# Fp16 gating intermediates, layer norm by activations per group, rearranged first loads and VectorE work among the sums

### Which function is being tuned?

```python
D_MODEL = 1024; BATCH = 8; SEQ = 4096
Q_BLOCK = 128; EPS = 1e-6   # 8 heads x 64, 8 groups x 64, SGU_CHUNK 128

def spatial_gating(u, v, ln_g, ln_b, w_s, b_s):
    mu = jnp.mean(vf, axis=-1, keepdims=True)          # vf: v in float32, per group of 64
    var = jnp.mean(jnp.square(vf - mu), axis=-1, keepdims=True)
    vn = (vf - mu) * lax.rsqrt(var + EPS) * ln_g + ln_b
    mixed = jnp.einsum('gts,bnsgc->bntgc', w_masked, vn) + b_s
    return u * mixed

def reference(...):
    h = rmsnorm(x, norm_g)
    proj = jnp.einsum('bsd,de->bse', h, w_in)
    q, k, v, z_a, u_b, v_b, z_b, g_a, g_b = jnp.split(proj, pts, axis=-1)
    y_a = stick_breaking_attention(q, k, v) * jax.nn.silu(z_a)
    # per head: w[t, s] = sigmoid(z[t, s]) * prod over s < j < t of (1 - sigmoid(z[t, j])), s < t
    y_b = spatial_gating(jax.nn.gelu(u_b), jax.nn.gelu(v_b), ...) * jax.nn.silu(z_b)
    p_a = jnp.einsum('bse,ed->bsd', y_a, w_up_a)
    p_b = jnp.einsum('bse,ed->bsd', y_b, w_up_b)
    merged = jax.nn.sigmoid(g_a) * p_a + jax.nn.sigmoid(g_b) * p_b
    x = x + jnp.einsum('bsd,de->bse', merged, w_out)
    return rmsnorm(x, final_norm_g)
```

### What does the change do?

The gating's intermediates (the GELU buffers `xv`, `wq` and `tm`, the last also holding the halves of the merge) become fp16, and the squares for the variance get buffers of their own (`lsq`). The layer norm's two VectorE passes per block (`ln_c`, `ln_vn`) go; instead ScalarE applies scale and bias with one activation per group of 64 columns, 8 per block (`act_vn`), and VectorE makes the bias (`ln_nb`) and one more small mean. The first x blocks are all issued at the start, the first weights are loaded in eight pieces of 256 columns after two x blocks have landed, each waited for where it is first read, and the later casts start four blocks later. At a `c` tick, TensorE may run ahead in the filler as far as banks are emptied by VectorE alone, and VectorE empties them there ahead of its scaling of the products.

```diff
-    xv = [uview(40 * KB + 2 * KB * i, 2 * KB, F32) for i in range(4)]
+    xv = [uview(40 * KB + KB * i, KB, F16) for i in range(4)]
...
-    tm = [uview(62 * KB + 2 * KB * i, 2 * KB, F32) for i in range(4)]
-    wq = [uview(70 * KB + 2 * KB * i, 2 * KB, F32) for i in range(2)]
+    tm = [uview(62 * KB + KB * i, KB, F16) for i in range(4)]
+    lsq = [uview(66 * KB + 2 * KB * i, 2 * KB, F32) for i in range(2)]
+    wq = [uview(70 * KB + KB * i, KB, F16) for i in range(2)]
...
+        def among_sums(self, cols):
+            last = reach(cols)
+            while self.due is not None and (self.due[0] <= cols or (self.due[1] is not None and self.due[1] < last)):
                 self.due = next(self.gen, None)
...
+    def strict(x):
+        return x[0] in ("T", "dv", "vl", "s") or (x[2] == 0 and x[0] in ("mm", "v", "pa", "pb", "o"))
+    def dve_alone(x, cols):
+        if x[0] in ("pa", "pb"):
+            return x[2] > 0 and END[NO["g" + x[0][1], x[1], x[2]]] <= cols
+        return x[0] == "gb" or (x[0] == "ga" and x[2] > 1)
+    REACH = {}
+    def reach(cols):
+        if cols not in REACH:
+            r = r0 = len([c for c in END if c <= cols])
+            while r < NO["pa", NT - 1, 0] and (START[r] <= cols or (not strict(FILLS[r]) and all(
+                    dve_alone(FILLS[f], cols) and not by_act(*FILLS[r - 3]) for f in range(r0, r - 2)))):
+                r += 1
+            REACH[cols] = r
+        return REACH[cols]
...
-        start = START[r] + (END[r] - START[r]) * part // 2
-        waits = x[0] in ("T", "dv", "vl", "s") or (x[2] == 0 and x[0] in ("mm", "v", "pa", "pb", "o"))
-        return start, start if waits or r < 3 or r >= NO["pa", NT - 1, 0] else END[r - 3]
+        return START[r] + (END[r] - START[r]) * part // 2, r
...
-        for blk in range(4):
-            e.dma_start(out=x0[blk], in_=x_d[blk * 128:(blk + 1) * 128, :]).then_inc(d_x1[blk % 2], 16)
-            if blk == 0:
-                e.dma_start(out=c32, in_=cst_d).then_inc(d_cst, 16)
-                e.dma_start(out=g1, in_=g1_d).then_inc(d_g1, 16)
-            if blk % 2 == 1:
-                e.wait_ge(d_x1[0], 16 * (blk // 2 + 1))
-                e.wait_ge(d_x1[1], 16 * (blk // 2 + 1))
-        e.wait_ge(d_w1a, 16 * 8)
+        sp_x1(e, 0)
+        e.dma_start(out=c32, in_=cst_d).then_inc(d_cst, 16)
+        sp_x1(e, 1)
+        e.dma_start(out=g1, in_=g1_d).then_inc(d_g1, 16)
+        for blk in range(2, 6):
+            sp_x1(e, blk)
+        e.wait_ge(d_w1[7], 16)
         e.dma_start(out=ws32, in_=wsT_d).then_inc(d_ws, 16)
...
-        sp_x1(e, 4)
-        sp_x1(e, 5)
...
-                if t == 0 and m == 0:
-                    e.wait_ge(d_w1a, 16 * 8)
-                if t == 0 and m == 8:
-                    e.wait_ge(d_w1b, 16 * 8)
+                if t == 0 and m % 2 == 0 and m <= 12:
+                    for j in ((m // 2,) if m < 8 else (m // 2 + 2,) if m < 12 else (4, 5)):
+                        e.wait_ge(d_w1[j], 16)
...
-                e.wait_ge(v_ln, NLN * t + LN["vn", 3])
+                e.wait_ge(a_vn, 4 * t + 4)
...
-                    along.ahead(pace(r))
+                    along.among_sums(pace(r))
...
+                elif m == 2:
+                    act_vn(e, t, 0)
+                else:
+                    act_vn(e, t, 2)
...
+                elif m == 2:
+                    act_vn(e, t, 1)
+                elif m == 3:
+                    act_vn(e, t, 3)
...
-        if j in (6, 7):
-            e.wait_ge(v_ln, NLN * t + LN["s2", 3 if j == 6 else 2])
-        if t > 0 and j in (4, 5):
+        if t > 0 and j >= 4:
             e.wait_ge(v_m, 8 * t)
...
-    def lsq_buf(b):
-        return tm[3 - b % 2]
     def act_lsq(e, t, b):
         e.wait_ge(v_g, 8 * t + b + 1)
-        if b >= 2:
-            e.wait_ge(v_ln, NLN * t + LN["s2", b - 2])
-        elif t > 0:
-            e.wait_ge(v_m, 8 * t)
-        e.activation(out=lsq_buf(b), in_=xv[b], func=AF.Square).then_inc(a_lsq, 1)
+        if b >= 2 or t > 0:
+            e.wait_ge(v_ln, NLN * (t if b >= 2 else t - 1) + LN["s2", (b + 2) % 4])
+        e.activation(out=lsq[b % 2], in_=xv[b], func=AF.Square).then_inc(a_lsq, 1)
+    def act_vn(e, t, b):
+        e.wait_ge(v_ln, NLN * t + LN["nb", b // 2 * 2])
+        if t > 0:
+            e.wait_ge(a_os, 4 * t)
+        for g in range(8):
+            ins = e.activation(out=vn3[:, b, g * 64:(g + 1) * 64], in_=xv[b][:, g * 64:(g + 1) * 64], func=AF.Identity,
+                               scale=c_vr(b)[:, g:g + 1], bias=c_qq(b)[:, g:g + 1])
+        ins.then_inc(a_vn, 1)
...
-            yield at(due_of(x))
+            yield due_of(x), (NO[x] if dve_alone(x, START[NO[x]]) else None)
...
-                    ln_c(e, t, 0)
-                    ln_c(e, t, 1)
-                elif m == 2:
-                    ln_vn(e, t, 0)
-                    ln_c(e, t, 2)
-                    ln_c(e, t, 3)
...
+                    ln_nb(e, t, 0)
                 elif m == 2:
-                    ln_vn(e, t, 1)
-                elif m == 3:
-                    ln_vn(e, t, 2)
-                    ln_vn(e, t, 3)
+                    ln_nb(e, t, 2)
...
+        if t > 0:
+            e.wait_ge(a_vn, 4 * (t - 1) + b + 2)
+        e.tensor_scalar(out=c_s1(b, 2), in0=c_s1(b, 2), scalar1=1.0 / 64, scalar2=None, op0=ALU.mult).then_inc(v_ln, 1)
+        e.wait_ge(v_ln, n0 + LN["mu", b])
...
-        e.scalar_tensor_tensor(out=c_vr(b, 2), in0=c_s2(b, 2), scalar=64.0, in1=c_qq(b, 2), op0=ALU.mult,
+        e.scalar_tensor_tensor(out=c_vr(b, 2), in0=c_s2(b, 2), scalar=1.0 / 64, in1=c_qq(b, 2), op0=ALU.mult,
...
-    def ln_c(e, t, b):
-        e.scalar_tensor_tensor(out=g8(xv[b]), in0=g8(xv[b]), scalar=64.0,
-                               in1=c_s1(b).unsqueeze(2).to_broadcast([128, 8, 64]),
-                               op0=ALU.mult, op1=ALU.subtract).then_inc(v_ln, 1)
-    def ln_vn(e, t, b):
+        e.tensor_scalar(out=c_vr(b, 2), in0=c_vr(b, 2), scalar1=EPS, scalar2=None, op0=ALU.add).then_inc(v_ln, 1)
+    def ln_nb(e, t, b):
         e.wait_ge(g_vr, 2 * t + b // 2 + 1)
-        e.wait_ge(v_ln, NLN * t + LN["c", b])
-        if b == 0 and t > 0:
-            e.wait_ge(a_os, 4 * t)
-        e.tensor_tensor(out=g8(vn3[:, b, :]), in0=g8(xv[b]), in1=c_vr(b).unsqueeze(2).to_broadcast([128, 8, 64]),
-                        op=ALU.mult).then_inc(v_ln, 1)
+        e.scalar_tensor_tensor(out=c_qq(b, 2), in0=c_s1(b, 2), scalar=-1.0, in1=c_vr(b, 2), op0=ALU.mult,
+                               op1=ALU.mult).then_inc(v_ln, 1)
...
+            if r < NTK and ENT[r][0] == "c":
+                if ENT[r - 1][0] == "z":
+                    dve_pr(e, ENT[r - 1][1])
+                along.among_sums(pace(r))
...
-            if 0 < r <= NTK and ENT[r - 1][0] == "z":
+            if 0 < r < NTK and ENT[r - 1][0] == "z" and ENT[r][0] == "z":
                 dve_pr(e, ENT[r - 1][1])
...
-        for c in range(8):
-            e.dma_start(out=W1[:, c, 0:1024], in_=win_d[c * 128:(c + 1) * 128, 0:1024]).then_inc(d_w1a, 16)
-        for c in range(8):
-            e.dma_start(out=W1[:, c, 1024:2048], in_=win_d[c * 128:(c + 1) * 128, 1024:2048]).then_inc(d_w1b, 16)
         e.memset(tiny, 2.0 ** -25).then_inc(g_tiny, 1)
         e.memset(nh, -0.5).then_inc(g_nh, 1)
+        for blk in range(2):
+            e.wait_ge(d_x0[blk], 16)
+        for j in (0, 1, 2, 3, 6, 7, 4, 5):
+            e.dma_start(out=W1[:, :, 256 * j:256 * (j + 1)],
+                        in_=win_d[:, 256 * j:256 * (j + 1)].rearrange("(c p) n -> p c n", p=128)).then_inc(d_w1[j], 16)
...
-            while n < NWC * (blk - 3) // (NB - 4):
+            while n < NWC * (blk - 7) // (NB - 8):
```

More of the change, by code:

```diff
@@ L142, in sems @@
         return [sem("%s_%d" % (name, i)) for i in range(n)]
-    d_cst, d_g1, d_fg, d_lg, d_bs, d_ws, d_mk, d_w1a, d_w1b, d_wc = (
+    d_cst, d_g1, d_fg, d_lg, d_bs, d_ws, d_mk, d_wc = (
         sem("d_cst"), sem("d_g1"), sem("d_fg"), sem("d_lg"), sem("d_bs"), sem("d_ws"), sem("d_mk"),
-        sem("d_w1a"), sem("d_w1b"), sem("d_wc"))
+        sem("d_wc"))
+    d_w1 = sems("d_w1", 8)
     v_cst, g_nh, g_tiny, g_wsb, t_rsum, v_negb = (
@@ L151, in build_nc @@
     t_f, a_f, v_f = sem("t_f"), sem("a_f"), sem("v_f")
-    d_x1 = sems("d_x1", 2)
+    d_x0, d_x1 = sems("d_x0", 4), sems("d_x1", 2)
     a_ss, v_ts, g_rs, v_hb, a_zs = sem("a_ss"), sem("v_ts"), sem("g_rs"), sem("v_hb"), sem("a_zs")
@@ L165, in build_nc @@
         sem("g_vr"))
-    v_yb, v_m, v_os, a_os, g_or, v_fin = sem("v_yb"), sem("v_m"), sem("v_os"), sem("a_os"), sem("g_or"), sem("v_fin")
+    a_vn, v_yb, v_m, v_os, a_os, g_or, v_fin = sem("a_vn"), sem("v_yb"), sem("v_m"), sem("v_os"), sem("a_os"), sem("g_or"), sem("v_fin")
     def c_ss(blk):
@@ L390, in to @@
                 self.due = next(self.gen, None)
-        def ahead(self, cols):
-            while self.due is not None and self.due[1] <= cols:
+        def among_sums(self, cols):
+            last = reach(cols)
```

(47 more changed lines are left out.)

### What did one profiled run look like?

The page is one execution under the profiler, slowest core; times in us unless marked ns, Lnnn a source line. Parts: engine busy times, 40 slices in busy tenths (PEclk is TensorE's granted clock), DMA queues, the critical chain, the costliest instruction groups (busy, mean ns, idle before and its releaser), DMA issues.

```text
span 1909.0 us, 26282 instructions; the slowest of 8 cores (1893.2 to 1909.0 us)
## 1 busy us (share of the span) xinstructions
PE 1535.2 (80%) x7287; PEld 572.1 (30%) x7287; DVE 1231.6 (65%) x1617; ACT 1168.5 (61%) x1439; POOL 179.8 (9%) x172
## 2 busy tenths in 40 slices
PE   2679878889767788888879877887987887888676
PEld 1234323333222222232323322332332332333222
DVE  1334546666465955876786677588578768866944
ACT  1236657778577565866766576585667557666621
POOL 3111111101000100200110010011002001001100
PEclk9889889989888889898989898998999899899878
DMA  9987656654413323343423343343343233334213
GB/s 219 167 122 142 110 126 89 129 109 65 105 49 125 108 83 115 118 149 124 150 92 108 133 130 110 124 153 102 108 161 126 86 117 133 122 108 174 92 64 132
DMA packets 116876, 228.01 MB, mean 119 GB/s; under 512 B 49920, under 2 KB 80128, under 8 KB 109568
## 3 DMA queue, kind: packets, MB, share of 16 engines
q1 hardware_dynamic: 79536, 193.83, 32.4%
q0 software_dynamic: 37200, 32.51, 10.9%
HBM read 200.09 MB, written 53.48 MB: 133 GB/s over the span
## 4 chain that ended last, share of the span: by engine, by line
PE 55%; ACT 13%; issue 12%; DVE 11%; DMA 7%; DVEq 1%; ACTq 0%; POOL 0%; SPq 0%; POOLq 0%
PE ps L683 12%; PE ps L638 8%; PE lp L737 8%; PE ps L769 6%; PE ps L700 6%; PE ps L710 5%; PE lp L741 3%; ACT ring L912 3%; DMA dv_s<-U 3%; ACT X L928 2%; DVE ring L1191 2%; ACT L L922 2%; PE ps L641 2%; DMA U<-x 2%; PE ps L670 2%
## 5 line engine op out<-in xcount | busy, mean ns | idle before, releaser
L912 ACT ACTIVATE ring<-lp 128x1024 f16<-128x1024 f32 x576 | 586.6, 1029 | 465.7 <-PE lp L737 317.3
L1191 DVE TENSOR_TENSOR ring<-ring 128x1024 f16<-128x1024 f16 x500 | 343.9, 688 | 152.6 <-ACT ring L912 146.1
L1199 DVE TENSOR_TENSOR ring<-ring,X 128x4096 f16<-128x4096 f16 x144 | 329.1, 2287 | 144.9 <-ACT X L928 144.8
L737 PE MATMUL lp<-q,kT 64*128 64x512 bf16 x1152 | 260.6, 446 | 104.2 <-ACT ring L912 61.3
L683 PE MATMUL ps<-U 128*128 128x512 bf16 x1024 | 267.0, 403 | 20.0 <-DVE U L1048 8.3
L638 PE MATMUL ps<-U 128*128 128x512 bf16 x768 | 195.9, 399 | 19.6 <-DVE U L1102 9.4
L737 PEld LDWEIGHTS lp<-q,kT 64*128 64x128 bf16 x1152 | 81.2, 132 | 354.7 <-issue 353.7
L769 PE MATMUL ps<-ring,dvb 128*64 128x512 f16 x1152 | 175.2, 431 | 13.1 <-DVE ring L1199 12.9
L710 PE MATMUL ps<-U 128*128 128x512 bf16 x512 | 129.7, 398 | 28.7 <-DVE U L1170 28.7
L676 PE MATMUL ps<-U 128*128 128x512 bf16 x512 | 135.9, 409 | 20.4 <-DVE U L1048 18.6
L700 PE MATMUL ps<-U 128*128 128x512 bf16 x512 | 136.6, 403 | 8.7 <-DMA U<-y_s 6.4
(11 more groups left out here) (83 smaller groups left out, 1552.4 us busy)
## 6 DMA issues: line engine op xcount, KB each, us to landing
U<-w_s SPq DMA_DIRECT2D x64, 768.0 KB, 4.6
U<-w_s SPq DMA_DIRECT2D x40, 1024.0 KB, 6.9
U<-x SPq DMA_DIRECT2D x60, 512.0 KB, 8.3
out<-U POOLq DMA_DIRECT2D x32, 512.0 KB, 3.2
hT_s<-U SPq DMA_DIRECT2D x8, 1024.0 KB, 6.4
U<-hT_s SPq DMA_DIRECT2D x8, 1024.0 KB, 9.1
dvb<-dv_s SPq DMA_DIRECT2D x20, 256.0 KB, 4.8
dvb<-dv_s SPq DMA_DIRECT2D x36, 128.0 KB, 4.2
```

What stands on the lines that cost most here:

```text
L737: ins = e.matmul(ps[:, hh * 512:(hh + 1) * 512], lhsT=kT[HP[hh], p, base + i:base + 128 * G:G], rhs=qb[ch % 4][HP[hh], :], start=True, sto ...
L912: e.activation(out=ring[:, k % NRING, :], in_=ZP[TICK["z", k] % 2], func=AF.Sigmoid, scale=-0.125).then_inc(a_sig, 1)
L1191: e.tensor_tensor(out=ring[:, k % NRING, :], in0=ring[:, (k - 1) % NRING, :], in1=ring[:, k % NRING, :], op=ALU.mult).then_inc(v_pr, 1)
L1199: e.tensor_tensor(out=ring[:, k:k + 4, :], in0=ring[:, k:k + 4, :], in1=Xb[s % 4].unsqueeze(1).to_broadcast([128, 4, 1024]), op=ALU.mult). ...
```

### How fast was the old version?

| | before |
|---|---|
| time, median of 3 (lowest to highest) | 1912.19 us (1911.67 to 1927.36) |
| profiled execution: its own time / span of its slowest core | 1910.51 / 1909.0 us |
| busy: TensorE, VectorE, ScalarE | 1535.2, 1231.6, 1168.5 us (80, 65, 61% of the span) |
| first 24 us: TensorE busy, DMA moved | 1.01 us, 202 GB/s |
| 24 to 48 us | 10.28 us, 238 GB/s |
| 48 to 72 us | 21.90 us, 181 GB/s |
| 72 to 96 us | 10.13 us, 151 GB/s |
| 720 to 960 us: TensorE, VectorE, ScalarE busy | 204.07, 171.56, 166.31 us |

### What was predicted before the run?

It took DMA bytes to bound the head and neither VectorE nor ScalarE alone to set the end after it. From 1912 us it subtracted 25 at the head and 35 net after, giving 1852 us, range 1815 to 1890.

### Did it help?

The edit saved 0.8% of the run time.

The kernel after takes 1899.0 us against 1913.0 us before, as medians of 12 runs each; the ratio is 0.992, with a 95% interval from 0.990 to 0.994. In some executions the four cores of one die run at a lower granted clock and the time is some per cent longer, whatever the kernel; ratios, profiles and ranges of times here are of the others. The gain is 14 us where 60 were forecast, and 1899 lies above the range.

What follows compares the result with a forecast made beforehand.

Steps and rivals of the forecast that it cites:

- Neither engine sets the end alone: After the first score, VectorE and ScalarE each busy under three quarters of the time; gain is TensorE's waits, net 35 us.
- 77 us more ScalarE work: Layer norm on ScalarE: 256 activations of 64 columns, 2.4 us a block, 77 us in all.
- about 105 us less VectorE work: VectorE: about 190 fp16 products and sums save 65 us, two dropped layer-norm passes another 43 us.
- The way to slower that the prediction named: 32 ScalarE lumps of 2.4 us cost 77 us, VectorE gain off the chain, head 25 less: near 1964 us; slower 0.07.
- the 25 us at the head: Before the first attention score: earlier loads, bounded by DMA bytes, bring it from 111.18 to about 85 us.
- The activation was sized at 0.30 us: ScalarE's 64-column activation, from two measured lengths: 0.79 ns a column and 0.25 us fixed, thus 0.30 us each.
- An fp16 pass over 1024 columns takes what an fp32 one over 512 takes: VectorE's gating work: about 190 fp16 products and sums save 0.34 us each, 65 us.
- the 35 us: Net gain after the first score: TensorE's waits for banks and gating, part of idle at the sums, less held-up sigmoids.

### Why was the prediction wrong: eight short activations a block took back most of what the rest of the change gained?

The main cause: the layer norm was moved from VectorE to ScalarE, and with all the rest of the change in place that move alone costs 44 us (41 by the ratios to the kernel before). With the two VectorE passes put back the kernel took 1855 us, with the activations 1899. With one activation per block, seven of eight left out, it took 1837: 62 us less, for 61 us less work on ScalarE.

1. "Neither engine sets the end alone", and so 77 us more ScalarE work would cost less than about 105 us less VectorE work gains. This step failed. It was read from busy shares of the whole span, 65% and 61%, in which the layer norm's stage drowns. The 256 activations fall in the stretch of each tile between the last pieces of `u` and `z` and the mixing; in one such stretch ScalarE was busy 11.6 of 20.3 us before and 20.7 of 26.2 us after. Over 8 tiles the stage of the first merge gates and the mixing went from 138.4 to 173.1 us, and with VectorE's passes put back it took 131.2. VectorE was not short of time there (busy 12.6 of the 26.2 us), so its relief could not make up for it. The relief is worth something where ScalarE is not filled: with one activation per block the kernel took 18 us less than with VectorE's two passes.

2. The path is not the normalized data itself. TensorE's wait for it was 2.3 us in the whole run. It is the sigmoid of the scores, which stands behind the activations in ScalarE's order and frees the bank that the next scores need: that wait of TensorE rose from 61.3 to 82.7 us over the run, its longest from 1.9 to 3.5 us, and was 59.6 us with VectorE's passes put back. The logarithms of the attention stand in the same order: TensorE's sums waited 54.7 us for them, against 46.7 before and 39.6 with the passes put back. VectorE waits too: its product with the sigmoid of piece `z` waited 1.3 us for ScalarE before and 22.9 after. So a row in which TensorE waits for VectorE can have ScalarE behind it; how much of the 22.9 us reached the end is not shown, for TensorE's own waits for that product fell from 26.9 to 18.4 us.

```profile
PE lp L737 <- ACT ring L912: 61.3, 45, 1.9
...
DVE U L1048 <- ACT U L845: 1.3, 3, 0.5
```

```profile
PE lp L758 <- ACT ring L943: 82.7, 57, 3.5
...
DVE U L1073 <- ACT U L870: 22.9, 16, 2.3
```

3. The clock added to it. In the stage of the first merge gates and the mixing, over 8 tiles, the mean granted clock was 0.72, against 0.87 before and 0.87 with VectorE's passes put back, and TensorE was busy 108.4 us for the same 598 products that took it 87.6 before and 88.9 with the passes put back. So nearly 20 of the 42 us that the passes put back gained in that stage are clock. In one tile of it eight products of 512 columns took 3.57 us, 0.45 us each, the lower of the two levels (1.2 GHz), after TensorE had stood idle for 3.20 us; in the kernel before the same eight took 1.89 us, at the higher (2.4 GHz), after 1.32 us of idle time. Over the whole run the passes put back took 31 us off TensorE's idle time and 11.5 off its busy time (1526.2 to 1514.7 us); the latter is clock, for the products are the same.

4. The way to slower that the prediction named was this one: lumps of 2.4 us pushed whole into the chain, 77 us. That came true in its size: against a single activation per block, ScalarE had 61 us more work and the kernel took 62 us longer. But that way took the 25 us at the head as the only gain, and the rest of the change gained 58 us, the head included: with VectorE's passes put back the kernel took 1855 us against 1913. So the sum came out as a small gain.

5. The activation was sized at 0.30 us from two longer shapes, and the 256 at 77 us; they took 88.1 us, 344 ns each without overlap. The Trainium skill, "ScalarE: Activation LUTs", section "What ACT_TABLE_LOAD costs", gives 186 ns plus 0.833 ns a column, 93 ns more for each operand that is a pointer to one value per partition, and 93 ns of overlap between neighbours. By it one of these, with scale and bias both pointers, would take an estimated 425 ns, 332 after overlap; the trace agrees, with a mean of 436 ns and 344 without overlap. Either size gives a loss only if the engine is on the path, so this is the smaller error.

6. "An fp16 pass over 1024 columns takes what an fp32 one over 512 takes" is right, but half of 685 ns is not what 512 fp16 columns take: 417 ns was measured, so 192 products saved 52 us rather than 65. VectorE lost 82 us of work in all where 105 were forecast. The Trainium skill, "VectorE: DVE Perf Modes", section "The perf-mode tier table", gives a product of two bf16 tensors in SBUF double the rate of fp32 and a reduction single rate. This trace, in fp16 at 512 columns, agrees on the reduction (676 against 680 ns) and on a faster product, but by a factor of 1.64 (417 against 685 ns). The fp16 scalar_tensor_tensor of the GELU stayed at 690 ns (689 before).

7. The head was to give 25 us: the first score at about 85. It came at 105.4 us instead of 111.2 on the profiled core (104.2 and 110.8 in the medians of the cores), and by the first product of the gating branch 2 of these 6 us were left (571.2 against 573.4, medians of the cores). The loads did come earlier, but GpSimd now waited 21.5 us for a mask that is loaded behind the weights, with the norm of block 4 behind that in its order, VectorE 16.8 us behind GpSimd, and TensorE 14.6 us for a bank:

```profile
POOL wsb L1277 <- DMA ring<-msk: 21.5, 1, 21.5
...
DVE U L1016 <- POOL st L1297: 25.3, 5, 16.8
...
PE ps L642 <- DVE U L1028: 14.6, 1, 14.6
```

   With the norms put ahead of the mask the first score came 5.8 us earlier, not the 10 to 14 expected: a load of x (14.4 us) and one of q (14.8 us) were next. So the bytes did not set the first score: in the kernel after the mean busy share of the DMA engines was 0.50 from 48 to 72 us and 0.66 from 72 to 96 us, where it was about 1 before. With the norms put ahead the first product of the gating branch came 9 us earlier (562.2 against 571.2, medians of the cores); whether that reaches the end stayed open, at 1889 to 1899 us against 1897 to 1901.

8. The rule at the sums, which lets TensorE run ahead into banks that VectorE alone empties, was one of the gains folded into the 35 us, and it is worth 21 us beside the activations and 25 without them. With VectorE's passes and without the rule the kernel took 1880 us. With VectorE's passes and with the rule it took 1855, close to the 1852 forecast for the whole change. That is luck: the kernel was another one, the head gave 6 us at most for 25, and the rest gave more than its 35; it is no support for the sum.

### What carries over to other kernels?

Cost an engine's extra work in the stretch where it falls and by what stands behind it in that engine's order, not against its busy share of the whole run: here 61 us more work on an engine that was 61% busy before cost 62 us, since it falls in stretches that the engine then fills. Splitting one pass into eight short instructions multiplies the fixed part (88.1 us for what took 26.3 in single passes). An engine that frees buffers for another is a bad place for bursts that the other has to wait out; whether shorter bursts of the same sum would have cost less was not tried. When loads are moved earlier, look for the small load that now comes last and for the in-order engine that waits for it ahead of work that others need.

### What did the runs show of the hardware?

Eight activations of 64 columns with a scale and a bias per partition took 2.75 us back to back. One activation of 512 columns with the same operands took 822 ns, so eight groups cost over three times one pass. Identity brought no table load with it: there are 87 loads in the profile after as in the one before. A product of two tensors in fp16 of 512 columns took 61% of the time of one in fp32, not half. In one stage of the 8 tiles the same 598 products kept TensorE busy for 108.4 us at a mean granted clock of 0.72 and for 88.9 us at 0.87.
